# Moving the row gathers behind the value gathers of the same step in GpSimd's queue of indirect DMAs

## What was changed

A row gather's sorting key was the step at which its slot comes free, less one; it is now that step itself. Parts and picks keep their keys. A row gather whose slot comes free in the same step as a part's is thereby issued behind that part and its pick (ties are sorted 0 part, 1 pick, 2 row). In stages that don't number their steps, all rows of the stage carry the stage's own step. Number, size and destination of the gathers stay as they are.

```diff
@@ -2182,7 +2182,7 @@
     first, last = job.batches_fetched, max(job.batches_fetched, job.batch)
     ahead = min(len(value_slots(k)) // STRIPS, len(k.windows) - (first - last if first > last else 0))
     batches = range(first, max(last, min(last + ahead, job.open_batches())))
-    wanted, picked = [(place_row(job, r).step - 1, 2, r, 0) for r in rows], 0
+    wanted, picked = [(place_row(job, r).step, 2, r, 0) for r in rows], 0
     for m in batches:
         place = place_batch(k, m)
         picked = max(picked, place.step)
```

## The computation

```python
def peer(h, p):
    ...
        best, pos = lax.top_k(cand, PEER_TOPK)
        eidx = jnp.take_along_axis(cidx, pos, axis=-1)
        gw = jax.nn.softmax(best, axis=-1)
        u = jnp.take(p['peer_u'], eidx, axis=0)
        act = jax.nn.gelu(jnp.einsum('td,thkd->thk', hc, u).astype(jnp.float32), approximate=False) * gw
        v = jnp.take(p['peer_v'], eidx, axis=0)
        return jnp.einsum('thk,thkd->td', act.astype(hc.dtype), v)
```

```python
    def step(S, inp):
        w_t, k_t, v_t, kk_t, a_t = inp[:5]
        sa = jnp.einsum('bhvk,bhk->bhv', S, kk_t)
        S = (S * w_t[:, :, None, :]
             - sa[..., None] * (kk_t * a_t)[:, :, None, :]
             + v_t[..., None] * k_t[:, :, None, :])
```

## The kernel as it stood

| | before |
|---|---|
| median of 3 runs | 5006.49 us (4991.44 to 5008.49) |
| the profiled execution's own time | 5006.49 us |
| its span | 5004.6 us |
| busy: PE / DVE / POOL / ACT | 3571.9 / 2506.5 / 1710.3 / 1019.6 us |
| HBM read, mean rate | 1110.08 MB, 222 GB/s |
| stretch 1250 to 1650, per 50 us: row gathers | 8 to 18 |
| the same stretch: part gathers | 12 to 20 |
| the same stretch: DMA busy share | 0.80 to 0.91 |

### One profiled run, no edit

How to read it: one execution, slowest core, us unless ns; L and a number is a source line. 1 busy time by engine, 2 the same in 40 slices (tenths; PEclk the granted TensorE clock), 3 DMA queues, 4 the chain that set the end, 5 groups by cost and what they waited for, 6 DMA issues and landing times. The chain is left out here.

```text
span 5004.6 us, 86176 instructions
## 1 busy us (share of the span) xinstructions
PE 3571.9 (71%) x35566; PEld 2707.7 (54%) x35566; DVE 2506.5 (50%) x5810; ACT 1019.6 (20%) x2594; POOL 1710.3 (34%) x1745
## 2 busy tenths in 40 slices
PE   7989986996666796855644599898711215788898
PEld 6777764885444462654431178776600001576687
DVE  2846538668566335786661023564687560243410
ACT  1224411122222211333210022342200000112200
POOL 0000001335767346356777600000277777100000
PEclk9999987997878897877776799999865666899999
DMA  5432234877888588677999934001599999422352
GB/s 212 130 118 103 103 118 181 315 249 236 306 287 317 211 329 332 224 253 268 331 336 408 376 123 138 11 3 60 176 371 409 403 404 409 157 72 83 101 185 76
DMA packets 298615, 1116.59 MB, mean 223 GB/s; under 512 B 33648, under 2 KB 39040, under 8 KB 289664
## 3 DMA queue, kind: packets, MB, share of 16 engines
q0 software_dynamic: 221184, 805.40, 43.8%
q1 hardware_dynamic: 77056, 305.85, 17.5%
HBM read 1110.08 MB, written 1.05 MB: 222 GB/s over the span
## 5 line engine op out<-in xcount | busy, mean ns | idle before, releaser
L2136 POOL DMA_INDIRECT ring<-in_peer_u,expert_number x624 | 706.5, 1132 | 1164.6 <-DVE expert_number L2447 566.0
L2093 DVE CUSTOM_DVE_ANT_0 ring<-ring,tok 128x1024 f32<-128x1024 f32 x624 | 755.0, 1223 | 353.4 <-DMA ring<-in_peer_u,expert_number 340.9
L2119 PE MATMUL psum<-spare,picked 128*32 128x512 f32 x1472 | 263.5, 851 | 460.2 <-POOL picked L2170 361.4
L2119 PEld LDWEIGHTS psum<-spare,picked 128*32 128x32 f32 x1472 | 56.2, 133 | 658.5 <-issue 658.4
L2150 POOL DMA_INDIRECT spare<-in_peer_v,expert_turned x368 | 353.9, 962 | 99.4 <-issue 90.2
L184 PE MATMUL psum<-h,weight_ring 128*128 128x256 f32 x1472 | 329.9, 388 | 22.6 <-PEq L96 22.6
L184 PEld LDWEIGHTS psum<-h,weight_ring 128*128 128x128 f32 x1472 | 287.2, 195 | 64.8 <-issue 23.9
L1824 PE MATMUL psum<-h,weight_ring 128*128 128x256 f32 x1344 | 295.8, 382 | 6.8 <-PEq L96 6.8
L1824 PEld LDWEIGHTS psum<-h,weight_ring 128*128 128x128 f32 x1344 | 255.9, 191 | 45.4 <-issue 10.8
L1340 PE MATMUL psum<-h,weight_ring 128*128 128x256 f32 x1056 | 239.0, 389 | 8.7 <-PEq L96 8.7
L1340 PEld LDWEIGHTS psum<-h,weight_ring 128*128 128x128 f32 x1056 | 204.7, 195 | 41.9 <-issue 12.6
(11 more groups left out here) (613 smaller groups left out, 7026.8 us busy)
## 6 DMA issues: line engine op xcount, KB each, us to landing
weight_ring<-in_w_in SPq DMA_DIRECT2D x210, 512.0 KB, 3.5
ring<-in_ada_w SPq DMA_DIRECT2D x24, 1024.0 KB, 11.5
weight_ring<-in_w_q SPq DMA_DIRECT2D x48, 512.0 KB, 3.6
weight_ring<-in_ada_w SPq DMA_DIRECT2D x16, 1024.0 KB, 6.3
weight_ring<-in_w_out SPq DMA_DIRECT2D x32, 512.0 KB, 3.4
gate_ring<-in_w_gate SPq DMA_DIRECT2D x32, 512.0 KB, 3.4
weight_ring<-in_w_mlp_in SPq DMA_DIRECT2D x32, 512.0 KB, 3.6
ring<-in_w_mlp_out SPq DMA_DIRECT2D x8, 2048.0 KB, 7.9
```

Of the source, the lines that this page charges most:

```text
L2093: dve.tensor_tensor_reduce(place.rows, place.rows, b.tok[:, tile, :], 1.0, 0.0, ALU.mult, ALU.add, b.dots[:, tile, slot:slot + 1]).then_in ...
L2119: mm = pe.matmul(out, place.window.columns[:, strip, first:first + STRIP], part.rows[:, 512 * half:512 * half + 512], start=(m % BATCHES = ...
L2136: pool.indirect_dma_start(place.rows, None, b.tables["u"], bass.IndirectOffsetOnAxis(ap=b.number[:, r:r + 1], axis=0)).then_inc(place.sem, 16)
```

## On the chip

The edit cost 1.3% of the run time.

| | before | after |
|---|---|---|
| median of 4 runs | 5005.77 us | 5070.21 us (5063.3 to 5076.38) |
| ratio after / before | | 1.0133, 95% interval 1.0114 to 1.0152 |
| span of the profiled execution | 5004.6 us | 5054.1 us |
| mean granted clock of TensorE in it | 0.846 | 0.846 |
| busy PE / DVE / POOL | 3571.9 / 2506.5 / 1710.3 us | 3558.8 / 2506.0 / 1704.3 us |

The account below looks back on a forecast made before the run. It took the order of GpSimd's one gather queue, feeding VectorE and TensorE without slack, as the bound. 14 units times (6 opening loss minus 2.5 end gain) gave +49, taken as +40 us: 5006 + 40 = 5046 us, range 4975 to 5105 us.

Parts of the forecast that it names:

- No work added or removed, only the order in one queue: In GpSimd's gather queue: the change puts a row gather behind its own step's parts and pick, with the same work.
- The opening loses 5 to 7 us for each unit: At a unit's opening, parts and pick hold the queue 7.1 us, making VectorE's first row late: +5 to +7 us per unit.
- Single gathers moved at the steps where TensorE uses a batch: Row gathers at TensorE's batch steps also go behind parts and pick; named as moved, given no size.
- The unit's end gives back 2 to 3 us in each unit: At a unit's end, parts go up to 6.4 us sooner, ahead of a waiting row gather; 2 to 3 us taken back.
- 14 units: Recurrence units in the two stretches, about 390 us from 1250 and 300 us from 2300, where GpSimd gathers both tables.
- The sum: Over both stretches: 14 units times (6 minus 2.5) is +49 us, taken as +40 us, giving 5046 us.
- The last step, from 49 to 40 us for an overlap of the waits: Over the whole kernel: the summed +49 us was lowered to +40 us because waits overlap.
- The way to the other side: Four slots absorb opening waits, late parts gain 6.4 us in 10 to 14 units: 4950 us; faster by over 0.5%: 0.2.

## Looking back

### Why the prediction was right in direction and range, and where its sum was wrong

The main cause of the slowdown is this: VectorE works on rows from a ring of four slots, and the change lets four gathers for TensorE (the parts) and the copy of their weights (the pick) go ahead of the gathers that refill this ring, at two places of each recurrence unit that holds both kinds of gather (its work is divided into numbered steps) where VectorE has no landed row in reserve and where the recurrence waits for VectorE. With only the four row gathers of a unit's opening moved the kernel took 43 us more (5041.57 against 4998.53 us), with only the two row gathers of step 9, late in the unit's inversion, 47 us more (+0.94%, 5048.81 against 4998.99 us). Against this stands a gain at the unit's end: with only those gathers moved the kernel took 17 us less (-0.34%, 4982.04 against 4998.53 us). The whole change cost 64 us (5005.77 to 5070.21 us). The forecast was 5046 us, within 4975 to 5105 us.

- **No work added or removed, only the order in one queue.** Right. The busy time of VectorE is 2506.5 us before and 2506.0 us after, and GpSimd's 1710.3 and 1704.3 us.
- **The opening loses 5 to 7 us for each unit, as the parts and the pick hold the queue for 7.1 us ahead of the row that VectorE needs next.** Right in mechanism and size. With the opening rows moved alone, the opening grew by 6.0 us in the mean of the nine units that hold both kinds of gather, and in the unit looked at VectorE's wait went from 2.51 to 7.23 us, followed by 7.07 us of TensorE's for the sum behind it. Issue to use of the row was 6.0 us before and 6.2 us after (1430.02 to 1436.22), so that the lateness is that of the issue and not of a slower transfer. What the forecast did not have is that part of it comes back: of 54 us in the nine openings, 16 us were regained in the piece of the unit behind them.
- **Single gathers moved at the steps where TensorE uses a batch were named, but got no term of the sum.** This is the step that failed. At step 4, early in the inversion, this was right: moved alone its row changed the time by 0.01%. At step 9 it was not: its two rows cost as much as the opening, 47 us. The rows that the prediction reads end at 1434.30 us, ahead of this place in the same unit. The profile before shows it 20 us further on: from 1454.31 us three row gathers, the last two of them those of step 9, each wait for VectorE to free a slot, with VectorE waiting for rows itself, and the four parts and the pick follow right behind:

```profile
1452.81 1.23 DVE L2093 CUSTOM_DVE_ANT_0 ring<-ring,tok 128x1024 f32<-128x1024 f32 x1 [5.23 <-DMA ring<-in_peer_u,expert_number]
...
1454.31 0.94 POOL L2136 DMA_INDIRECT ring<-in_peer_u,expert_number  x1 [2.16 <-DVE dots L2093]
...
1455.96 0.94 POOL L2136 DMA_INDIRECT ring<-in_peer_u,expert_number  x1 [0.71 <-DVE dots L2093]
...
1457.75 0.94 POOL L2136 DMA_INDIRECT ring<-in_peer_u,expert_number  x1 [0.86 <-DVE dots L2093]
1459.00 1.11 POOL L2150 DMA_INDIRECT weight_ring<-in_peer_v,expert_turned  x1 [0.31 <-issue]
...
1463.33 1.23 DVE L2093 CUSTOM_DVE_ANT_0 ring<-ring,tok 128x1024 f32<-128x1024 f32 x1
```

  Gathers that go the moment a slot is free, for an engine that has just waited 5.23 us, leave no reserve: what goes ahead of them is lost nearly in full. With the two moved alone, the parts and the pick held the queue for 6.3 us in this unit and its second half grew by 5.9 us; in the eight units it grew by 4.3 to 7.5 us each.
- **The unit's end gives back 2 to 3 us in each unit, up to 6.4 us in single ones, since the parts no longer stand behind a row gather that waits for VectorE.** Right in mechanism, and 2.1 us in the mean of eight units (-16.8 us) with only the end's rows moved; but spread otherwise: 3.4 to 6.6 us shorter in the first four of the nine units, 3.6 us longer in the fifth, next to nothing in the second stretch. With the whole change the ends of those four units got 8.7 to 11.8 us shorter; why by so much more than the parts of the change give one by one is not shown.
- **14 units.** Wrong: nine units have both kinds of gather. The two stretches of 390 and 300 us were divided by about 50 us for a unit, but such a unit takes 67 to 80 us. The estimate per opening held; multiplied by 14, the opening term came out at 84 us for a measured 43 us, and the end term at -35 us for -17 us.
- **The sum.** +40 us was put together from an opening twice too large, an end twice too large and a missing term of +47 us. These nearly cancel, and that is luck: the direction and the range held while the build-up did not. The parts measured one by one give 43 + 47 - 17 = +73 us, 1.47%, against 1.33% (1.14 to 1.52) for the whole. The last step, from 49 to 40 us for an overlap of the waits, rested on no row.
- **The way to the other side, late parts gaining more than the openings lose.** It exists (-17 us alone, and -40 us of unit ends within the whole change), but the openings were not absorbed by the four slots, and alone the gain stayed smaller than either of the losses. Its price was off too: 6.4 us in 10 to 14 units are 64 to 90 us, not 55.

In the first of the two stretches (1250 to 1640 us before, 1250 to 1660 us after) TensorE's waits for parts fell by 48.3 us and VectorE's for rows rose by 46.9 us, and yet the five units there took 28 us longer. The reason is in TensorE's other waits: in the inversion and the products behind it, it waited 76.7 us more for VectorE (39.2 us before, 115.9 us after), as a late row makes VectorE's next sum late and the next product needs that sum. 76.7 less 48.3 us is 28.4 us; with one wait for a pick that grew by 10.0 us and 7.7 us less of busy time that makes some 31 us, close to the 28 us.

Left open is why the openings of the last three units (14 to 16) lost less with the whole change (1.7 to 4.0 us) than with the opening rows alone (6.9 to 8.2 us), and whether a fifth row slot would take the loss away; that was not run.

The profile's bar of a gather on GpSimd is short, 0.94 us, while its row lands 6.5 us (median, after the change) after issue. The Trainium skill, "Perfetto Trace Analysis", section "DMA Instruction — SWDGE (GPSIMD)", says that such a bar ends when the descriptors have been generated and not when the data have moved; the trace agrees. So the price of an order in this queue is read at the user's wait and not at the gather's bar.

### What to carry to other kernels

When one queue feeds two engines, look at every place where the order changes and ask of each user whether it has landed data in reserve: gathers that each wait for a slot to be freed, while the user waits for data, show a ring without reserve, and what was put ahead of them cost nearly its full time here (6.3 us of queue, 5.9 us of unit). Where the queue's head waits for one engine while the other starves, the other order gained here (-17 us). A rule by one key for all places mixes losses and gains: its parts measured +43 (opening), +47 (step 9), 0 (step 4) and -17 us (end). Count the repetitions from the starts of one instruction, not from a guessed length.

### What the runs showed of the hardware that was not expected

A 512 KB indirect gather of rows took 6.5 us in the median from issue to landing after the change (4.1 to 10.4 us; before it 6.6 us, 5.4 to 9.8 us), over all such gathers of the kernel. In the units with both kinds of gather the DMA engines were busy for 0.83 of the time after and 0.87 to 0.90 before. The Trainium skill, "DMA: Bandwidth & Descriptors", section "Anatomy of one DMA — SWDGE (gpsimd) path", fits a time of about 2.0 us plus the bytes over 436 GB/s, which for 512 KB would be an estimate of 3.2 us; here the measurement is twice that, and decides. Several gathers share the engines here, so that the two are not the same case. In the median the new order made no row land slower.
